# Expert tokens fetched by indirect DMA from rows stored in DRAM, and a fifteenth weight slot

## What was changed

The token rows h2tok are also stored in DRAM as token_rows, by four DMAs that ACT issues among its copies. dve_router keeps, beside the eight values, their positions (max_index after each round, no match_replace in the last). Positions and values (16 x 64) are turned by four small matmuls into one column of 128 token numbers and one of 128 weights for each pair. POOL then fetches for every pair its 128 rows of 4 KB from token_rows by an indirect DMA into one of two buffers (token_in). pe_gather only turns these (eight transposes for a pair). The matrix for the scatter comes from one DVE instruction for a pair (dve_spread): a row of token numbers compared with the column of picks, times the weight. hot, whot, the scan, pe_hot_turn and act_hot_turn go. The buffers are in the first half of yT, which held h2tok; its second half becomes weight slot 14, the fifteenth, and SP waits for the stores before it loads unit 14 there. The rotation SLOTS has 15 entries now. The diff, without the renamed semaphores:

```diff
@@ -210,6 +211,7 @@
+        token_rows = nc.dram_tensor("token_rows", (S, D), F32).ap()
@@ -271,7 +273,7 @@
-        ws = WeightStream([sem(f"weights_full_{u}") for u in range(14)], sem("weights_used"))
+        ws = WeightStream([sem(f"weights_full_{u}") for u in range(15)], sem("weights_used"))
@@ -1764,6 +1766,9 @@
+        def sp_await_rows(sp):
+            sp.wait_ge(sem("stored"), 16 * LT)
+
@@ -1841,14 +1846,18 @@
-        hot = [pairwise.take(LT, P) for _ in range(2)]
+        token_row = pairwise.take(S)
+        token_in = yT.rearrange("p k n -> p (k n)")
+        token_in = [token_in[:, D * m:D * m + D] for m in range(2)]
...
-        whot = [ex.take(LT, P) for _ in range(2)]
+        ex.take(D)
...
-        slotT = rt.take(LT, NE)
+        pick_at = rt.take(CAP)
+        pick_index = rt.take(2, PAIRS)
+        pick_weight = rt.take(PAIRS)
@@ -1857,6 +1866,8 @@
+        top_at = rt.take(8, 8).bitcast(U32)
+        token_index = pick_index[:, 0, :].bitcast(U32)
@@ -1921,10 +1932,12 @@
                 pe_turn_tokens(pe, n)
-            await_once(pe, "slots_row")
-            for t in range(LT):
-                mm = pe.transpose(psum[:, 7, t * NE:(t + 1) * NE], row_a[0:NE, t * P:(t + 1) * P], ident[0:NE, 0:NE])
-            mm.then_inc(once("slots_turned"), 1)
+            await_once(pe, "picks")
+            for m, picks in enumerate((pick_at[0:NE, :], top8[0:NE].rearrange("p r j -> p (r j)"))):
+                for e in range(2):
+                    mm = pe.matmul(psum[64 * e:64 * e + 64, 7, PAIRS * m:PAIRS * m + PAIRS], picks,
+                                   ident[0:NE, 0:NE].rearrange("p (i e) -> p e i", e=2)[:, e, :], start=True, stop=True)
+            mm.then_inc(once("picks_turned"), 1)
@@ -1940,6 +1953,10 @@
+                if at_ in (2, 3, 5, 7):
+                    t = n // 2
+                    act.wait_ge(sem("htok_out"), at_ + 1)
+                    act.dma_start(token_rows[t * P:(t + 1) * P, :], h2tok[:, t, :]).then_inc(sem("stored"), 16)
@@ -1981,50 +1998,49 @@
                 dve.drain()
-                dve.match_replace(work[(r + 1) % 2], top8[0:NE, r, :], work[r % 2], -1.0)
+                if r < CAP // 8 - 1:
+                    dve.match_replace(work[(r + 1) % 2], top8[0:NE, r, :], work[r % 2], -1.0)
+                dve.max_index(top_at[0:NE, r, :], top8[0:NE, r, :], work[r % 2])
                 dve.drain()
-            chosen = row_b[0:NE, :]
-            dve.tensor_scalar(chosen, work[0], 0.0, None, ALU.is_lt)
-            dve.drain()
-            dve.tensor_tensor_scan(row_work[0:NE, :], chosen, chosen, 0.0, ALU.add, ALU.max)
-            dve.drain()
-            dve.tensor_tensor(row_work[0:NE, :], row_work[0:NE, :], chosen, ALU.mult)
-            dve.drain()
-            dve.tensor_scalar(row_a[0:NE, :], row_work[0:NE, :], 1.0, None, ALU.subtract).then_inc(once("slots_row"), 1)
-            await_once(dve, "slots_turned")
-            dve.tensor_copy(slotT, psum[:, 7, 0:LT * NE].rearrange("p (t e) -> p t e", t=LT))
-            dve.drain()
-            dve_hot(dve, 0)
-
-        def dve_hot(dve, i):
-
-            if i >= 2:
-                dve.wait_ge(sem("gathered"), 2 * (i - 1))
-                dve.wait_ge(sem("hot_turned"), i - 1)
-            for t in range(LT):
-                dve.tensor_tensor(hot[i % 2][:, t, :].rearrange("p (e c) -> p e c", e=2), bmid(slots, 2),
-                                  bcast(slotT[:, t, 2 * i:2 * i + 2], CAP), ALU.is_equal)
-            dve.drain()
-            dve.sem_inc(sem("one_hot"), 1)
-            for t in range(LT):
-                dve.tensor_tensor(whot[i % 2][:, t, :].rearrange("p (e c) -> p e c", e=2),
-                                  hot[i % 2][:, t, :].rearrange("p (e c) -> p e c", e=2),
-                                  bcast(aff[:, t, 2 * i:2 * i + 2], CAP), ALU.mult)
-            dve.drain()
-            dve.sem_inc(sem("weighted_hot"), 1)
+            dve.tensor_copy(pick_at[0:NE, :], top_at[0:NE].rearrange("p r j -> p (r j)"))
+            dve.drain()
+            dve.sem_inc(once("picks"), 1)
+            await_once(dve, "picks_turned")
+            dve.tensor_copy(token_index, psum[:, 7, 0:PAIRS])
+            dve.tensor_copy(pick_index[:, 1, :], psum[:, 7, 0:PAIRS])
+            dve.tensor_copy(pick_weight, psum[:, 7, PAIRS:2 * PAIRS])
+            dve.drain()
+            dve.sem_inc(once("picks_out"), 1)
+
+        def dve_token_row(dve):
+            for j in range(S // CAP):
+                dve.tensor_scalar(token_row[:, CAP * j:CAP * j + CAP], slots, float(CAP * j), None, ALU.add)
+            dve.drain()
+
+        def dve_spread(dve, i):
+
+            dve.tensor_scalar(turned_hot[i % 2], token_row, pick_index[:, 1, i:i + 1], pick_weight[:, i:i + 1],
+                              ALU.is_equal, ALU.mult).then_inc(sem("hot_out"), 1)
+
+        def pool_gather(pool):
+            pool.wait_ge(sem("stored"), 16 * LT)
+            await_once(pool, "picks_out")
+            for i in range(PAIRS):
+                if i >= 2:
+                    pool.wait_ge(sem("gathered"), 2 * (i - 1))
+                pool.indirect_dma_start(token_in[i % 2], None, token_rows,
+                                        bass.IndirectOffsetOnAxis(ap=token_index[:, i:i + 1], axis=0))\
+                    .then_inc(sem(f"rows_in_{i % 2}"), 16)
...
             if half == 0:
-                pe.wait_ge(sem("one_hot"), i + 1)
-            if i == 0:
-                pe.wait_ge(sem("htok_out"), 8)
+                pe.wait_ge(sem(f"rows_in_{i % 2}"), 16 * (i // 2 + 1))
             if i >= 2:
...
             for k in range(4):
-                for t in range(LT):
-                    mm = pe.matmul(psum[:, 6 + half, k * P:(k + 1) * P], h2tok[:, t, (4 * half + k) * P:(4 * half + k + 1) * P],
-                                   hot[i % 2][:, t, :], start=(t == 0), stop=(t == LT - 1))
+                mm = pe.transpose(psum[:, 6 + half, k * P:(k + 1) * P],
+                                  token_in[i % 2][:, (4 * half + k) * P:(4 * half + k + 1) * P], ident)
             mm.then_inc(sem("gathered"), 1)
@@ -2035,20 +2051,6 @@
-        def pe_hot_turn(pe, i):
-            pe.wait_ge(sem("weighted_hot"), i + 1)
-            if i < PAIRS - 1:
-                pe.wait_ge(sem("gather_out"), 2 * (i + 1) + 1)
-            else:
-                pe.wait_ge(sem("scatter_out"), KC * (i - 1) + 7)
-            for t in range(LT):
-                mm = pe.transpose(psum[:, 6, t * P:(t + 1) * P], whot[i % 2][:, t, :], ident)
-            mm.then_inc(sem("hot_turned"), 1)
-
-        def act_hot_turn(act, i):
-            act.wait_ge(sem("hot_turned"), i + 1)
-            act.activation(turned_hot[i % 2], psum[:, 6, :], ACT.Copy).then_inc(sem("hot_out"), 1)
-
@@ -2057,6 +2059,10 @@
                 pe.wait_ge(sem("ys_out"), i + 1)
+                if i < PAIRS - 1:
+                    pe.wait_ge(sem("gather_out"), 2 * (i + 1) + 1)
+                else:
+                    pe.wait_ge(sem("scatter_out"), KC * (i - 1) + 7)
             if n == 1 and i < PAIRS - 1:
@@ -2078,15 +2084,15 @@
-        branch_cols = arena[:, BT_LO:BT_LO + 12288]
+        branch_cols = arena[:, BT_LO:BT_LO + 16384]
...
-            at = 2048 * s
+            at = 2048 * (s if s < 14 else 15)
...
-        SLOTS = [4, 5, 8, 9, 12, 13, 10, 11, 6, 7, 0, 1, 2, 3]
+        SLOTS = [4, 5, 8, 9, 12, 13, 10, 11, 6, 7, 0, 1, 2, 3, 14]
@@ -2120,8 +2126,6 @@
-                    if q == 2:
-                        pe_hot_turn(pe, i)
@@ -2199,9 +2202,9 @@
+            dve_token_row(dve)
...
-                if i < PAIRS - 1:
-                    dve_hot(dve, i + 1)
+                dve_spread(dve, i)
@@ -3351,19 +3354,19 @@
-            sp.wait_ge(sem("stored"), 16 * LT)
+            sp.wait_ge(sem("stored"), 16 * 2 * LT)
...
-        BETWEEN = {"mod": {1: sp_setup_late}, "merge": {3: sp_x_again}, "experts": {SLOTS.index(0) - 1: sp_await_w_out}}
+        BETWEEN = {"mod": {1: sp_setup_late}, "merge": {3: sp_x_again}, "experts": {SLOTS.index(0) - 1: sp_await_w_out, SLOTS.index(14) - 1: sp_await_rows}}
...
-        POOL_STEPS = [pool_hg, pool_merge]
+        POOL_STEPS = [pool_hg, pool_merge, pool_gather]
```

More of the change, by code:

```diff
@@ L7 @@
 I32 = mybir.dt.int32
+U32 = mybir.dt.uint32
 ALU = mybir.AluOpType
@@ L196, in mixed_block_kernel @@
         ONCE = {
-            "pe_once": ['rows1_turned', 'rows_turned', 'router_bias', 'aff_turned', 'slots_turned', 'rows2', 'fin_sum', 'spread', 'columns'],
+            "pe_once": ['rows1_turned', 'rows_turned', 'router_bias', 'aff_turned', 'picks_turned', 'rows2', 'fin_sum', 'spread', 'columns'],
             "act_once": ['c_exp', 'aff_exp', 'dt_added', 'row_ln', 'fin_root', 'spread_copied', 'decays', 'row_exp'],
```

(3 more changed lines are left out.)

## The program it belongs to

```python
def expert_choice_ffn(h, router_w, w_gate, w_up, w_down):
    bsz, n, d = h.shape
    cap = CAPACITY_FACTOR * n // N_EXPERTS                       # 64
    aff = jax.nn.softmax((h @ router_w).astype(jnp.float32), axis=-1)
    w_sel, idx = lax.top_k(aff.transpose(0, 2, 1), cap)
    xs = jax.vmap(lambda hb, ib: hb[ib])(h, idx)
    hid = jax.nn.silu(jnp.einsum('becd,edf->becf', xs, w_gate)) * jnp.einsum('becd,edf->becf', xs, w_up)
    ys = jnp.einsum('becf,efd->becd', hid, w_down) * w_sel[..., None].astype(h.dtype)
    return jax.vmap(lambda yb, ib: jnp.zeros((n, d), h.dtype).at[ib.reshape(-1)].add(yb.reshape(-1, d)))(ys, idx)
```

## The kernel as it stood

| what | value |
|---|---|
| median of the runs | 2751.68 us |
| profiled execution | 2754.7 us |
| its span | 2752.9 us |
| mean granted clock of TensorE | 0.989 |
| PE busy | 2667.6 us, 97% of the span |
| experts, first to last expert matmul | 1338.20 to 1807.9 us |
| DMA in 1346 to 1795 us | 409 GB/s |

### One profiled run, no edit

How to read it: one execution, slowest core, us unless ns; L and a number is a source line. 1 busy time by engine, 2 the same in 40 slices (tenths; PEclk the granted TensorE clock), 3 DMA queues, 4 the chain that set the end, 5 groups by cost and what they waited for, 6 DMA issues and landing times.

```text
span 2752.9 us, 33182 instructions
## 1 busy us (share of the span) xinstructions
PE 2667.6 (97%) x13084; PEld 1873.1 (68%) x13084; DVE 1303.1 (47%) x2417; ACT 560.8 (20%) x942; POOL 170.4 (6%) x140
## 2 busy tenths in 40 slices
PE   6999999999899999999799999999999999999998
PEld 3788888887667666787443333334595877888887
DVE  4255665655465666645311111146473335654654
ACT  3121212222234344311111010122322113000001
POOL 0122211220000000232000000000000000000000
PEclk9999999999999999999899999999999999999999
DMA  9721212211111121235799999952103421233231
GB/s 334 236 62 53 61 43 56 61 30 38 39 47 54 54 62 42 82 90 178 281 409 409 409 409 409 409 178 61 31 1 87 132 73 47 77 92 92 80 89 46
DMA packets 328720, 374.66 MB, mean 136 GB/s; under 512 B 11073, under 2 KB 274070, under 8 KB 325270
## 3 DMA queue, kind: packets, MB, share of 16 engines
q1 hardware_dynamic: 328326, 371.93, 39.8%
q10 hardware_dynamic: 272, 1.05, 0.1%
HBM read 370.85 MB, written 2.10 MB: 135 GB/s over the span
## 4 chain that ended last, share of the span: by engine, by line
PE 89%; DVE 5%; DMA 2%; DVEq 1%; ACT 1%; issue 1%; SPq 0%; ACTq 0%; POOLq 0%; POOL 0%
PE psum L1782 29%; PE psum L2169 12%; PE psum L1462 7%; PE psum L2347 5%; PE psum L720 3%; PE psum L1129 2%; PE psum L2071 2%; PE psum L2026 2%; PE psum L815 2%; PE psum L728 2%; PE psum L2885 2%; PE psum L705 2%; PE psum L1318 2%; PE psum L1370 2%; PE psum L1347 2%; PE psum L2967 1%
## 5 line engine op out<-in xcount | busy, mean ns | idle before, releaser
L1782 PE MATMUL psum<-arena 128*128 128x256 f32 x4144 | 908.6, 378 | 1.9 <-DVEq L1805 1.1
L1782 PEld LDWEIGHTS psum<-arena 128*128 128x128 f32 x4144 | 777.8, 189 | 121.0 <-issue 10.0
L2169 PE MATMUL psum<-arena 128*64 128x512 f32 x1536 | 347.8, 597 | 5.1 <-DMA arena<-in_w_down 3.5
L2169 PEld LDWEIGHTS psum<-arena 128*64 128x64 f32 x1536 | 103.4, 136 | 220.8 <-issue 217.2
L1462 PE MATMUL psum<-arena 128*128 128x256 f32 x896 | 206.6, 381 | 0.0
L1462 PEld LDWEIGHTS psum<-arena 128*128 128x128 f32 x896 | 164.7, 189 | 32.5 <-issue 11.7
L1814 DVE TENSOR_TENSOR arena<-psum,arena 128x256 f32<-128x256 f32 x66 | 28.1, 425 | 303.0 <-ACT arena L1827 183.5
L2076 DVE SCALAR_TENSOR_TENSOR arena<-psum,arena 128x512 f32<-128x512 f32 x64 | 48.1, 751 | 233.0 <-PE psum L2071 232.5
L2347 PE MATMUL psum<-arena 128*128 128x512 f32 (+1 forms) x416 | 157.5, 536 | 0.0
L2347 PEld LDWEIGHTS psum<-arena 128*128 128x128 f32 x416 | 79.8, 193 | 75.1 <-issue 70.8
L1789 POOL TENSOR_TENSOR arena<-arena 128x512 f32<-128x512 f32 x34 | 47.3, 1392 | 1090.5 <-DMA arena<-in_w_in 631.3
(11 more groups left out here) (407 smaller groups left out, 3294.7 us busy)
## 6 DMA issues: line engine op xcount, KB each, us to landing
arena<-in_w_gate SPq DMA_DIRECT2D x64, 1024.0 KB, 18.4
arena<-in_w_up SPq DMA_DIRECT2D x64, 1024.0 KB, 18.4
arena<-in_w_down SPq DMA_DIRECT2D x64, 1024.0 KB, 18.4
arena<-in_w_in SPq DMA_DIRECT2D x120, 512.0 KB, 4.5
arena<-in_ada_w SPq DMA_DIRECT2D x24, 1024.0 KB, 7.3
arena<-in_w_up SPq DMA_DIRECT2D x32, 512.0 KB, 5.4
arena<-in_w_down SPq DMA_DIRECT2D x32, 512.0 KB, 5.2
arena<-in_w_out SPq DMA_DIRECT2D x16, 512.0 KB, 4.0
```

The costliest lines, as they stand in the source:

```text
L1782: mm = pe.matmul(psum[:, base + b, c * HALF:(c + 1) * HALF], w, v, start=(first and q == 0 and m in (0, 2, 3, 4)), stop=(last and q == KC ...
L2169: mm = pe.matmul(psum[64 * e:64 * e + 64, bank + n, :], tokens(e, 2 * q + k), w[:, k, 512 * n:512 * n + 512], start=(q == 0 and k == 0), s ...
```

## Forecast, written ahead of the run

The weight stream, not PE, was taken to bound the experts; +5.6 us at their end and +4.4 us in the stage behind gave +10.0 on 2751.68, so 2761.7 us, own range 2757.5 to 2766, eight in ten 2755 to 2768.5.

## Timing with the edit

New time over old: 1.0033, so close to no change.

The changed kernel takes 2759.37 us in the median of seven runs (2756.61 to 2763.19), beside 2750.51 us for the kernel before on the same chip: a ratio of 1.0033, 95% interval 1.0023 to 1.0042, or some +9 us. The forecast was 2761.7 us, +10.0. The profiled execution took 2758.36 us with a span of 2756.5.

The account below looks back on a forecast made before the run.

Parts of the forecast that it names:

- The bound: Experts: the weight stream, 61.39 us a pair, is slower than PE at 60.30, so PE's savings there count nothing.
- Rival 1: Experts: the stream gives way and PE's saved gather work counts, some -40 us, 2712 us; chance 4%.
- Fetches beside the stream: Pairs 3 to 7: five fetches take 1.28 us each from the full weight stream, +6.4 us.
- Rival 2: Weight stream: fetches ride free in gaps of the first queue, +3.6 us in all, 2755.3 us; chance 10%.
- The slot: Before the stream's restart: a fifteenth slot lets one more unit load ahead, leaving 177, -2.56 us.
- Selection to fetch and the fetch: From selection to first expert matmul: indices, small matmuls and a 6.0 us fetch replace marking and gather, +0.5 us.
- The cold quarter: First expert quarter: without the gather to cover it, it runs at 1.2 GHz and ends later, +2.8 us.
- The last two units: End of the weight stream: pool2 units no longer come between the last two units, -1.5 us.
- The forecast for the stream: Restart to last quarter: the slot -2.56, fetches +6.4 and last two units -1.5, together +2.3 us.
- The stage behind: After the experts: shared semaphores delay pool2 until the last expert matmul ends, so PE waits before the raw pools, +4.4 us.
- the end of the experts: Last expert matmuls: +0.5 + 2.8 - 2.56 + 6.4 - 1.5 = +5.6 us later.

Follow-up runs that it names:

- three fetches: The changed kernel with own semaphores for pool2 and the fetches of pairs 3 to 7 left out: 2748.38 us, ratio 0.9996.
- second trace of before: The kernel before, unchanged, executed once more for its trace: 2749.34 us in a single execution.
- warm fetch: The changed kernel with own semaphores and twelve unused matmuls on PE from the last selection rounds to the first turns: 2752.14 us, ratio 1.0007.
- own semaphores: The changed kernel with pool2's four units on arrival semaphores 8, 9, 12 and 13 instead of 0 to 3: 2755.73 us, ratio 1.0029.
- before, warm longer: The kernel before with nine unused matmuls in the last selection rounds and one just ahead of the gather: 2747.49 us, ratio 0.9992.
- before, warm: The kernel before with five unused matmuls on PE in the last selection rounds, ahead of the gather: 2751.05 us, ratio 1.0003.

## Looking back

### Why the prediction was right, and where its steps were not

- *The bound.* Right, and it carried the rest: DMA at 409 GB/s with a share of 1.03 in both kernels, 50 us of new waits for weights, and 47 us less of PE work for nothing. Rival 1 falls: three fetches, with nearly all of the saved work, has a stretch only 2.9 us under the second trace of before, 2.6 of them the slot. The waits were forecast as some 9 us in all pairs; the first two pairs had none, as PE lived on the units loaded ahead, and the six others 7 to 10 us each.
- *Fetches beside the stream, +6.4.* Right in size and mechanism, by leaving out and doubling. Rival 2 (they ride free) falls.
- *The slot, -2.56.* 2.6 us in the traces' streams; the times do not show it.
- *Selection to fetch and the fetch: +0.5 forecast, -1.4 found.* Mis-sized twice. The indices cost 0.67 us each on the path and not 0.75, and the four small matmuls 0.60 us and not 0.95, so that POOL starts 19.4 us behind the first MAX8 and not 20.2. The fetch took 4.7 us where I took 6.0; the row of 4.5 us for direct DMAs would have been the better choice than the median of a stretch with a full queue. By the Trainium skill, "DMA: Bandwidth & Descriptors", section "Anatomy of one DMA — SWDGE (gpsimd) path", it would be an estimate of 3.2 us; the measured 4.7 lies 1.5 over it, and decides. The rule of the Trainium skill, "SBUF — State Buffer", section "SBUF: two separate sides", that DVE in a 2-port mode can keep GpSimd from writing descriptors, shows at most 0.2 us here: POOL's first fetch, beside DVE's small instructions, took 1.15 us, the others 0.94.
- *The cold quarter, +2.8.* The mechanism is right and shown by the warm fetch. The size is a matter of the execution: 6.5 us in one trace of the changed kernel, 5.1 in the other, for 3.7 before, so +2.8 and +1.4. The clock rose 5.6 us behind the first expert matmul in the one and 2.8 us behind it in the other.
- *The last two units, -1.5.* Wrong. I read a gap of 6.6 us as pool2's units in between. With own semaphores they are in between and the gap is 5.2; in the second trace of the kernel before it is 5.2 as well. The 6.6 was a unit that landed 1.5 us late. The forecast for the stream, +2.3 us, agrees with the first two traces (464.7 - 462.4) only because that of before has this late unit; against the second trace of before it is +3.7, which is the fetches less the slot.
- *The stage behind, +4.4.* The wait was right: first scatter at E + 7.15 (forecast 7.1), raw pools at E + 8.05 (7.9). The sum left out what I had just priced in the step above it, work at a low clock: behind the 4.4 us without work the clock was 0.64 in 1815 to 1819. The stage cost 6.4 and 7.8 us, 1.7 and 3.0 of them the clock.

In the stretch the end of the experts moved by +3.7 us, where the forecast had +5.6, and the stage behind by 6.4, where it had +4.4. The sum of 10.0 came out near the measured 9 because a head that was priced 1.9 us too high and a tail that was priced 2.0 us too low nearly cancel, which is luck. Of the 10.1 us between the first two traces, 6.4 are the tail. The other 3.7 are the fetches' 6.4 and the cold quarter's 2.8, less the slot (2.6), the earlier first matmul (1.4) and the late unit in the trace of before (1.5).

### What to carry to other kernels

Where an engine and a stream of weights are both full, compare their paces for one period before pricing anything: 60.3 against 61.4 us decided that all of PE's saved work was worth nothing, while 0.5 MB of new DMA traffic was charged in full. When the length of a buffer rotation changes, work out by hand who uses each slot and each semaphore last; here a semaphore shared with the next phase cost more than the new slot gave. And a wait on TensorE has two prices, its length and the clock behind it; matmuls of no use in the wait take the second one away, if little idle time is left between them and the real work.

### What the runs showed of the hardware

- An indirect fetch of 128 rows of 4 KB occupies POOL for 0.94 us (the first for 1.15). It landed in 4.3 us with nothing else in flight (the third fetch), in 4.6 beside the end of unit 14 and the second fetch (the first), and in 7.5 beside the saturated stream, and there it costs that stream 1.28 us, no more than its bytes.
- A max_index on 16 x 512 elements takes as long as a match_replace, 0.67 us.
- TensorE's clock held over 0.3 us without work ahead of the gather (before, warm longer) and over 2.4 us ahead of the turning of the picks (warm fetch). It was back at 1.2 GHz as the gather began in the run that had been idle for 3.7 and 1.3 us ahead of it (before, warm).
- From the first expert matmul to the restart it took 6.5 and 5.1 us in two executions of the changed kernel, and 3.7 with the clock at 1.00.
- A 1 MB unit of the saturated stream lands 2.6 us behind the one ahead of it, but two or three times in a stream of some 460 us without fetches it takes 3.8 to 4.1 us.
